# Quarter-wise means for the norms of two borders, and unread products on TensorE, in a two-block transformer kernel

## The diff under test

Three places differ. Before the first product, TensorE runs 21 products of the constant matrix with itself that nobody reads (`keep_warm`). At the border x2 and at the border after `w_o`, the sums over partitions come in four products (`quarter_sums`): the quarter q of the tokens lands on partitions 32q to 32q + 31, so that the roots are taken on a 128 x 128 tile, and four products with a matrix of 0 and 1/1024 (`to_rows`) spread them to a 128 x 512 bank. Sums of the first seven tiles are multiplied before the squares of the eighth are there, and those are added by products of their own. The diagonals and the memset of ones are gone, two loads of the small matrix are new, and unread products stand between the steps. At x2, ScalarE takes the root ahead of the plain square and of a weight split, and VectorE adds the last plain squares after two normed tiles.

```diff
     v[:, VEC["eps"]] = EPS
-    v[:, VEC["eps2"]] = EPS * EPS
+    v[:, VEC["eps_q"]] = EPS / D
+    v[:, VEC["eps2_q"]] = EPS * EPS / D
     v[:, VEC["one"]] = 1.0
...
     out["fold"] = (r[:, None] % 64 == r[None, :] % 64).astype(np.float32)
+    out["quarters"] = np.repeat(r[:, None] // (P // QB) == np.arange(QB)[None, :], P, axis=1).astype(np.float32) / D
     out["halves"] = ((r[:, None] // DH == r[None, :] // DH) / DH).astype(np.float32)
...
-        mean_yy, mean_uu, mean_xu, mean_xx = (b[:, 0:QB] for b in (c_bank, acc[1], acc[0], t_bank[0]))
-        tok_s, tok_m, tok_cm = (small[:, QB * i:QB * (i + 1)] for i in range(3))
-        ones, diag = ar(5)[:, 0:P], [ar(12), ar(13)]
+        QUARTER = P // QB
+        quarters = ar(1)
+        mean_yy, mean_uu, mean_xu, mean_xx = (b[:, 0:P] for b in (c_bank, t_bank[0], s_bank[0], s_bank[1]))
+        tok_s, tok_m, tok_cm = (ar(12)[:, P * i:P * (i + 1)] for i in range(3))
         row_s, row_cm = t_bank[1], s_bank[2]
+        tok_x2, mean_x2, row_x2 = ar(30)[:, 0:P], c_bank[:, 0:P], t_bank[1]
...
             pool.dma_start(fold_t[:, 0:P], d["fold"]).then_inc(rope_in, 16)
+            pool.dma_start(quarters, d["quarters"]).then_inc(quarters_in, 16)
...
                 pool.dma_start(early_raw[p], d["wearly"][:, p * PANEL:(p + 1) * PANEL]).then_inc(early_in, 16)
-
-            pool.wait_ge(merge_lo, KT - 1)
-            pool.memset(ones, 1.0).then_inc(ones_done, 1)
+            pool.dma_start(quarters, d["quarters"]).then_inc(quarters_in, 16)
...
                 return last
+
+            def keep_warm(n, dst):
+
+                for _ in range(n):
+                    nc.tensor.matmul(dst[:, 0:P], mean_sq[:], mean_sq[:], start=True, stop=True)
+
+            def quarter_sums(dst, src, first=True, last=True):
+                for q in range(QB):
+                    rows = slice(QUARTER * q, QUARTER * (q + 1))
+                    ins = nc.tensor.matmul(dst[rows, :], mean_sq[:, 0:QUARTER], src[:, P * q:P * (q + 1)], start=first,
+                                           stop=last, skip_group_check=True)
+                return ins
+
+            def to_rows(dst, tok):
+
+                for q in range(QB):
+                    cols = slice(P * q, P * (q + 1))
+                    ins = nc.tensor.matmul(dst[:, cols], quarters[:, cols], tok, start=(q == 0), stop=True,
+                                           skip_group_check=True)
+                return ins
...
+            pe.wait_ge(ones_set, 2)
+            keep_warm(21, c_bank)
             fox_step(0, 0, attend=False, late=False, start=True)
...
-            sum_squares("x2", PREP0["final"] + KT, ssum_g)
-
+            keep_warm(6, s_bank[2])
+
+            pe.wait_ge(prep_lo, PREP0["final"] + KT - 1)
+            quarter_sums(mean_x2, ssum_g, last=False)
+            pe.wait_ge(prep_hi, PREP0["final"] + KT)
+            quarter_sums(mean_x2, sq_g[(KT - 1) % 2], first=False).then_inc(norm_sum, 1)
+            keep_warm(3, s_bank[2])
+            pe.wait_ge(norm_rstd, NORM["x2"] + 1)
+            pe.wait_ge(quarters_in, 16)
+            to_rows(row_x2, tok_x2).then_inc(row_done, 1)
+            keep_warm(6, s_bank[2])
...
-            def token_means(dst, src, first=True, more=False):
-
-                for b in range(QB):
-                    ins = nc.tensor.matmul(dst[:, b:b + 1], src[:, b * P:(b + 1) * P], mean_sq[:, 0:1],
-                                           start=first and b == 0, stop=not more, skip_group_check=True)
-                return ins
-
-
+
+            pe.wait_ge(res_sum, KT)
+            quarter_sums(mean_xx, ssum_x).then_inc(mix_mean, 1)
             pe.wait_ge(prep_lo, PREP0["mix_y"] + KT - 1)
-            token_means(mean_yy, ssum, more=True)
+            quarter_sums(mean_yy, ssum, last=False)
+            pe.wait_ge(u_sum, KT - 1)
+            quarter_sums(mean_uu, ssum_u, last=False)
+            pe.wait_ge(xu_sum, KT - 1)
+            quarter_sums(mean_xu, ssum_xu, last=False)
             pe.wait_ge(prep_hi, PREP0["mix_y"] + KT)
-            token_means(mean_yy, sq[(KT - 1) % 2], first=False).then_inc(norm_sum, 1)
-            for sums, dst, src in ((u_sum, mean_uu, ssum_u), (xu_sum, mean_xu, ssum_xu), (res_sum, mean_xx, ssum_x)):
-                pe.wait_ge(sums, KT)
-                token_means(dst, src).then_inc(mix_mean, 1)
-            pe.wait_ge(ones_done, 1)
-            for i, row in enumerate((row_s, row_cm)):
-                for b in range(QB):
-                    pe.wait_ge(diag_done, QB * i + b + 1)
-                    ins = nc.tensor.matmul(row[:, b * P:(b + 1) * P], ones, diag[i][:, b * P:(b + 1) * P], start=(b == 0),
-                                           stop=True, skip_group_check=True)
-                ins.then_inc(row_done, 1)
+            quarter_sums(mean_yy, sq[(KT - 1) % 2], first=False).then_inc(norm_sum, 1)
+            pe.wait_ge(acc_free, FREE0["w_o"] + KT)
+            quarter_sums(mean_uu, sq_u[(KT - 1) % 2], first=False).then_inc(mix_mean, 1)
+            pe.wait_ge(xu_last, 1)
+            quarter_sums(mean_xu, x_u, first=False).then_inc(mix_mean, 1)
+            pe.wait_ge(norm_rstd, NORM["mix_y"] + 1)
+            pe.wait_ge(quarters_in, 32)
+            to_rows(row_s, tok_s).then_inc(row_done, 1)
+            keep_warm(4, up_bank[0])
+            pe.wait_ge(norm_rstd, NORM["cm"] + 1)
+            to_rows(row_cm, tok_cm).then_inc(row_done, 1)
+            keep_warm(6, up_bank[0])
...
-            def inverse_root(dst, mean, bias, done):
-
-                act.wait_ge(root_ln, roots.mark(act.activation(dst, mean, ACT.Ln, bias=bias)))
+            def inverse_root(dst, mean, bias, done, scale=1.0):
+
+                act.wait_ge(root_ln, roots.mark(act.activation(dst, mean, ACT.Ln, bias=bias, scale=scale)))
                 act.activation(dst, dst, ACT.Exp, scale=-0.5).then_inc(done, 1)
...
                 inverse_root(dst, c_bank[:], bias, norm_rstd)
+
+            def quarter_root(norm, dst, mean, bias=col("eps_q")):
+
+                act.wait_ge(norm_sum, norm + 1)
+                inverse_root(dst, mean, bias, norm_rstd, QUARTER ** -2)
...
                 act.activation(sq_g[s], x_tile(j), ACT.Square, scale=final_w[:, bass.ds(j, 1)]).then_inc(prep_hi, 1)
+                if isinstance(j, int) and j == KT - 1:
+
+                    quarter_root(NORM["x2"], tok_x2, mean_x2, col("eps2_q"))
                 act.activation(sq[s], x_tile(j), ACT.Square).then_inc(x_sq, 1)
...
             split(half0 + 1, 0, PANEL, None, early_hi[0])
-            root("x2", rstd, col("eps2"))
...
-            def to_diagonal(i, tok):
-                for b in range(QB):
-                    act.activation(diag[i][:, b * P:(b + 1) * P], ident[:], ACT.Copy, scale=tok[:, b:b + 1]).then_inc(diag_done, 1)
-
             t0 = TILE0["w_o"]
...
             act.wait_ge(early_lo_done, EARLY_W)
-            act.wait_ge(norm_sum, NORM["mix_y"] + 1)
-            inverse_root(tok_s, mean_yy, eps, norm_rstd)
-            act.wait_ge(norm_rstd, NORM["mix_y"] + 1)
-            to_diagonal(0, tok_s)
+            quarter_root(NORM["mix_y"], tok_s, mean_yy)
+            quarter_root(NORM["cm"], tok_cm, tok_m)
             split(up0 + 2, 1, PANEL, t0 + 8)
-            act.wait_ge(norm_sum, NORM["cm"] + 1)
-            inverse_root(tok_cm, tok_m, eps, norm_rstd)
-            act.wait_ge(norm_rstd, NORM["cm"] + 1)
-            to_diagonal(1, tok_cm)
             for k in range(KT):
...
             evac(KT - 1, 1)
-            sum_weighted(KT - 1, 1)
-            sum_plain(KT - 1, 1)
             split(half0 + 1, 0, early=(early_lo[0], early_hi[0]))
-            root_set("x2")
+            dve.wait_ge(row_done, 1)
+
+            dve.sem_inc(prep_lo, 1)
...
             for k in range(2):
-                normed(0, k, 1, rstd)
+                normed(0, k, 1, row_x2[:])
+            sum_plain(KT - 1, 1)
             for k in range(KT):
                 if k + 2 < KT:
-                    normed(0, k + 2, 1, rstd)
+                    normed(0, k + 2, 1, row_x2[:])
                 low_part(0, k, 0)
...
-                dve.wait_ge(prep_hi, j + (PREP0["mix_y"] + 1))
                 if j < KT - 1:
+                    dve.wait_ge(prep_hi, j + (PREP0["mix_y"] + 1))
                     dve.wait_ge(prep_lo, j + PREP0["mix_y"])
...
                     dve.wait_ge(xu_sum, j)
-                product = steps.mark(dve.tensor_tensor(x_u, x[:, j, :], ar(y_at + j), ALU.mult))
+                product = dve.tensor_tensor(x_u, x[:, j, :], ar(y_at + j), ALU.mult)
+                if j == KT - 1:
+                    product.then_inc(xu_last, 1)
+                    return
+                product = steps.mark(product)
                 dve.wait_ge(acc_free, j + (FREE0["w_o"] + 1))
...
-            dve.wait_ge(mix_mean, 1)
-            dve.tensor_tensor(tok_m, mean_uu, tok_s, ALU.mult).then_inc(prep_lo, 1)
+            part = 1.0 / QUARTER
             dve.wait_ge(mix_mean, 2)
```

(15 more changed lines are left out.)

## The computation

```python
def rms_norm(x, g):
    xf = x.astype(jnp.float32)
    y = xf * lax.rsqrt(jnp.mean(xf * xf, axis=-1, keepdims=True) + EPS)
    return (y * g.astype(jnp.float32)).astype(x.dtype)
...
    return rms_norm(x, final_norm_g)          # end of first_block
...
def second_block(x, c, ...):
        h = rms_norm_2(x, tm_pre_g[l]) * (1.0 + sc_t) + sh_t
        y = token_mixer(h, w_in[l], ..., w_o[l])      # ends in merged @ w_o
        x = x + g_t * rms_norm_2(y, tm_post_g[l])
        h = rms_norm_2(x, cm_pre_g[l]) * (1.0 + sc_c) + sh_c
        y = conv_ffn(h, ffn_w_up[l], ffn_dw_w[l], ffn_w_down[l])
        x = x + g_c * rms_norm_2(y, cm_post_g[l])
    return x
```

## Where the time went without the edit

| what | value |
|---|---|
| time, median of 3 runs | 2056.86 us (2053.86 to 2056.92) |
| the profiled execution's own time | 2054.82 us |
| its span | 2053.1 us |
| PE (TensorE) busy | 2008.8 us, 98% |
| DVE (VectorE) busy | 1121.8 us, 55% |
| ACT (ScalarE) busy | 791.7 us, 39% |
| chain of waits, one float32r product of 512 columns, 1680.10 to 1680.52 | 0.43 us |
| the same, 1682.98 to 1683.21 | 0.23 us |
| granted PE clock, 1190 to 1196 us / 1196 to 1198 us | 0.62 / 1.00 |
| granted PE clock, 1668 to 1670 us / 1670 to 1682 us / 1682 to 1684 us | 0.77 / 0.50 / 0.82 |
| float32 sum of squares over 512 tokens (a pair of instructions) at 1203.04 | 1.02 us |

### One profiled run, no edit

How to read it: one execution, slowest core, us unless ns; L and a number is a source line. 1 busy time by engine, 2 the same in 40 slices (tenths; PEclk the granted TensorE clock), 3 DMA queues, 4 the chain that set the end, 5 groups by cost and what they waited for, 6 DMA issues and landing times. The chain is left out here.

```text
span 2053.1 us, 27192 instructions
## 1 busy us (share of the span) xinstructions
PE 2008.8 (98%) x9266; PEld 1611.0 (78%) x9266; DVE 1121.8 (55%) x1645; ACT 791.7 (39%) x1220; POOL 19.2 (1%) x48
## 2 busy tenths in 40 slices
PE   8999999999998999999999989999999999999998
PEld 5777788888886677888888868768888888888887
DVE  5555446566655454543434569555444676564546
ACT  4444543232243344442322343355433444432322
POOL 0000000000000000000000000000000000000000
PEclk9999999999999999999999999999999989999999
DMA  4222235555522112222323223112223412223222
GB/s 152 85 86 86 72 102 184 189 200 185 205 98 71 48 46 63 94 99 92 102 92 112 82 84 101 62 52 73 83 93 101 134 52 72 97 98 102 93 97 87
DMA packets 60625, 206.60 MB, mean 101 GB/s; under 512 B 7084, under 2 KB 9660, under 8 KB 60560
## 3 DMA queue, kind: packets, MB, share of 16 engines
q1 hardware_dynamic: 57024, 195.46, 28.3%
q0 software_dynamic: 2384, 7.66, 1.6%
q10 hardware_dynamic: 1152, 2.62, 0.3%
HBM read 203.58 MB, written 2.13 MB: 100 GB/s over the span
## 5 line engine op out<-in xcount | busy, mean ns | idle before, releaser
L712 PE MATMUL bank<-b_hi,w_hi 128*128 128x512 f32 x2464 | 972.6, 395 | 17.7 <-DVE w_lo L2389 7.7
L714 PE MATMUL bank<-b_hi,w_lo 128*128 128x512 f32 x2464 | 962.3, 391 | 0.0
L713 PE MATMUL bank<-b_lo,w_hi 128*128 128x512 f32 x2464 | 962.1, 390 | 0.0
L2298 DVE TENSOR_TENSOR w_lo<-w_raw,w_hi 128x1024 fp32r<-128x1024 f32 (+2 forms) x320 | 383.1, 1198 | 359.7 <-ACT w_hi L1484 359.2
L712 PEld LDWEIGHTS bank<-b_hi,w_hi 128*128 128x128 f32 x2464 | 464.7, 189 | 126.4 <-issue 16.3
L714 PEld LDWEIGHTS bank<-b_hi,w_lo 128*128 128x128 f32 x2464 | 464.3, 188 | 97.6
L713 PEld LDWEIGHTS bank<-b_lo,w_hi 128*128 128x128 f32 x2464 | 464.7, 189 | 96.4 <-issue 2.4
L1484 ACT ACTIVATE w_hi<-w_raw 128x1024 fp32r<-128x1024 f32 (+2 forms) x320 | 330.1, 1032 | 335.5 <-PE bank L714 304.3
L2371 DVE TENSOR_TENSOR x<-bank,x 128x512 f32 (+1 forms) x80 | 55.2, 691 | 121.7 <-PE bank L714 114.1
L1706 ACT ACTIVATE arena<-arena 128x512 f32<-128x512 f32 x64 | 40.5, 633 | 199.1 <-DVE arena L2553 199.0
L3169 DVE SCALAR_TENSOR_TENSOR arena<-bank,vec,arena 128x511 f32<-128x511 f32 x88 | 65.7, 749 | 87.4 <-ACT arena L2195 82.1
(11 more groups left out here) (324 smaller groups left out, 1474.7 us busy)
## 6 DMA issues: line engine op xcount, KB each, us to landing
w_raw<-in_wstream SPq DMA_DIRECT2D x303, 512.0 KB, 3.4
arena<-in_ada SPq DMA_DIRECT2D x48, 512.0 KB, 3.5
w_raw<-in_wstream SPq DMA_DIRECT2D x16, 384.0 KB, 3.1
arena<-crow POOLq DMA_DIRECT2D x16, 256.0 KB, 4.8
w_raw<-in_wstream SPq DMA_DIRECT2D x12, 256.0 KB, 2.6
x<-in_xT ACTq DMA_DIRECT2D x4, 512.0 KB, 6.3
arena<-in_wearly POOLq DMA_DIRECT2D x4, 512.0 KB, 4.9
out_xT<-x SPq DMA_DIRECT2D x12, 128.0 KB, 1.7
```

The costliest lines, as they stand in the source:

```text
L712: nc.tensor.matmul(dst, whi, rhs_hi(k), start=(k == 0), stop=False)
L713: nc.tensor.matmul(dst, whi, rhs_lo(k), start=False, stop=False)
L714: last = nc.tensor.matmul(dst, wlo, rhs_hi(k), start=False, stop=(k == n - 1))
L2298: dve.tensor_tensor(lo, w_raw[slot][:, 0:width], hi.bitcast(F32), ALU.subtract).then_inc(w_lo_done, 1)
```

## On the chip

Run time stayed within half a per cent, down by 0.37%.

The changed kernel takes 2048.22 us (median of 17 runs; 16 of them lie between 2046.31 and 2049.85, one at 2054.13) against 2056.66 us for the kernel before. The medians differ by 8.4 us; the ratio of the runs is 0.9963, 95% interval 0.9956 to 0.9971, which is 7.6 us (6.0 to 9.0) less. Its profiled execution took 2047.79 us, with a span of 2045.9 us.

What follows compares the result with a forecast made beforehand. TensorE, busy 98% of the span, was taken to bound the kernel; only cold starts or waits could give time. Start -1.3, border after w_o -2.5 and x2 +0.2 made -3.6 us: 2053.2 us, range 2049.5 to 2056.8.

Steps and rivals of the forecast that it cites:

- the price of a group of sums: Border after w_o: each of seven groups of quarter sums costs 0.85 to 1.0 us, putting row_s near 1673.
- the norming 1.8 us sooner: Border after w_o: VectorE still scales, adds and norms after row_s, and starts norming about 1.8 us earlier.
- The start: Before the first product: unread products raise the clock, so the forget gates start about 1.3 us sooner; -1.3 us.
- Border x2: Shorter mean, but VectorE's weight split moves behind the root, so norming begins 0.9 us later; sum +0.2 us.
- a warm one: Border x2: if TensorE stays warm, the later norming is regained; -0.6 us.
- a cold one: Border x2: after about 2 us of idling TensorE may be cold again; +1.1 us.
- The clock after w_o: Border after w_o: a warm clock saves only 0.7 us more, as VectorE feeds one tile per 2.5 us.
- - 2.5: Border after w_o: norming about 1.8 us earlier and 0.7 us from a warm clock; -2.5 us.
- The way to the other side: Clock falls at both borders, unread products delay real ones: x2 and start cost 1.5 us each, w_o saves 1; about 2059.

## Afterwards

### Why the prediction had the direction right and the size wrong

**The main cause.** The kernel got 7.6 us faster (ratio 0.9963). The largest part is the wait between the last w_o product and the first hidden product, 13.50 us before and 8.15 after: 5.35 us. It got so short mainly because the four quarter products of a sum, each on 32 output partitions of its own, run beside each other: a group costs 0.26 us (40 instructions in 1.30 us), and four instructions that last 0.30 us each are done within 0.32. With the same products writing all 128 partitions they started 0.112 us apart, a group cost 0.92 us and the wait was 11.57 us; that is 3.42 of the 5.35 us. With the first product of a group writing all partitions and the other three crowded into one quarter of them, these three queued as well (0.109 us from start to start), a group cost 1.19 us and the wait was 13.45 us. The clock was at 1.00 through the whole wait in both. The other 1.93 us was not taken apart: the diagonals and one-column products are gone, the roots are taken on a tile a quarter as long, and the clock was at 0.50 for 9.8 us of the old wait.

With the sums 128 wide the whole gain was gone (ratio 0.9998), but not by the sums alone: at x2 the wait was 1.05 us longer than in the change, and the clock fell behind it, which took another 1.56 us.

**The step that failed: the price of a group of sums.** The prediction took each group at 0.85 to 1.0 us, as four products in a row, and so had the first row of roots near 1673 us and the norming 1.8 us sooner. It measured 0.26 us. The price for products in a row was right, as the sums 128 wide show (0.92 us); that they would run in a row was not. With sums that do cost 0.92 us the wait became 13.50 - 11.57 = 1.93 us shorter, about what was forecast; the other 3.42 us of the 5.35 are the mis-sized term. The Trainium skill, page "TensorE: Matmul & The Clock Gate", section "Why this matters for your kernels", says that matmuls with few output rows run concurrently when each output begins at a 32-partition strip of its own, and gives 2.38 times for three such tiles of 512 columns. The traces here agree: 0.92 over 0.26 is 3.5 times for four.

**The start: -1.3 us forecast, nothing measured.** The unread products were to let the forget-gate products start about 1.3 us sooner, and they did (14.80 against 16.10). But the sum of squares behind them waits for VectorE's additions (1.04 us of waiting), and the weight-panel product behind that began at 22.13 us against 22.12. In the three traces with unread products at the start it began at 22.09 to 22.17, in the four without at 22.03 to 22.44. The failed step was to take an earlier start of the gates as time; what bounded the stretch behind them was not looked up.

**Border x2: +0.2 us forecast, -1.83 measured.** Two errors. Norming was to begin 0.9 us later behind the moved weight split; it began 0.37 us earlier (5.86 us after the last feed-forward product, 6.23 before). In the trace before, the sum that the forecast started from took 2.07 us, since the clock had fallen to 0.50 just ahead of it; the quarter sums took 0.78. The cost of the moved split was there all the same: in the change norming starts as that split ends (1188.11 us and 1.22 us of length; norming at 1189.25). Where the old code ran its sum at full clock, in a run that changed nothing at x2, the sum took 1.13 us and norming began after 5.28 us, 0.58 us sooner than in the change. With sums of 0.92 us a group the first product behind the border came 0.67 us later than before. The second error is the clock. The prediction weighed a warm one (-0.6) against a cold one (+1.1): it stayed at 1.00, and from the first product to the end of the stage it took 12.28 us instead of 13.73. Without any unread products that stage took 21.74 us, as before the change (21.67), with the clock at 0.50. So at x2 the whole gain is the clock.

**The clock after w_o: -0.7 us forecast, -0.48 measured.** From the first hidden product to the end of the stage it was 23.64 us before and 23.16 after, so this term was near. Without unread products the clock fell just ahead of the first hidden product and was low for 5.9 us behind it (3.8 in the kernel before, where it had fallen 9.8 us ahead of that product); beside the run without them the unread products are worth 1.46 us.

**Sum.** Forecast -1.3 - 2.5 + 0.2 = -3.6 us; measured 0 - 5.83 - 1.83 = -7.66 us in the traces. The median of 2048.22 us lies below the range of 2049.5 to 2056.8. The way to the other side, unread products that delay the first real ones, was seen in small (first product at 8.12 us instead of 7.66) and cost nothing, as VectorE set the pace behind it.

### What to carry to other kernels

Sums over partitions on a waiting path can be cut by giving each slice of tokens its own quarter of the output partitions, so that the products run side by side and the functions behind them see a tile a quarter as long (a root function on it took 0.37 us, on the full tile 0.69); price such a group as one product, not as four. Unread products pay where the next real stage would start at the low clock (1.90 us at x2, 1.46 after w_o), and not where another engine sets the pace (nothing at the start) or where they stand in the chain itself (3.14 us lost in the old border after w_o, 16.64 against 13.50). They do not make the clock certain: with sums 128 wide it fell at x2 although they were there. A trace whose clock fell inside the stretch is a poor base for a price: the old sum at x2 took 2.07 us in one trace and 1.13 in another. Before an earlier start is counted as time, the next wait behind it must be read.

### What the runs showed of the hardware that was not expected

The clock can fall while TensorE is recorded as busy. With one-column products and unread ones mixed at the old border after w_o, TensorE was busy for all of every microsecond from 1665 to 1670, and the granted clock still went from 1.00 to 0.79 and 0.50.

The same wait can go with a fall of the clock in one trace and without one in another. Away from the change, near 622 us, both kernels wait about 2.0 us (2.03 and 2.04) ahead of the same product. The clock of the kernel before, then of the kernel after:

```profile
622.00:624.00 2.00, 1.45 (x6) 1.05 (x6) 0.49 (x1) 0.39 (x1) 0.00 (x0) 1.00 0.58 231
624.00:626.00 2.00, 2.00 (x9) 1.47 (x8) 1.28 (x2) 1.88 (x3) 0.00 (x0) 1.00 0.01 4
...
1318.00:1320.00 2.00, 2.00 (x6) 1.54 (x5) 1.62 (x4) 1.20 (x2) 0.00 (x0) 0.50 0.00 0
```

```profile
622.00:624.00 2.00, 1.48 (x4) 1.00 (x5) 0.46 (x1) 0.31 (x1) 0.00 (x0) 0.81 0.66 246
624.00:626.00 2.00, 2.00 (x5) 1.05 (x4) 1.23 (x1) 1.41 (x2) 0.00 (x0) 0.50 0.00 0
...
1318.00:1320.00 2.00, 2.00 (x10) 1.66 (x9) 1.89 (x4) 0.93 (x1) 0.00 (x0) 1.00 0.00 0
```

It fell in the kernel after near 624 us and in the kernel before near 1318 us, at about 1.6 us each; in this pair the two cancel. The wait near 622 us is 2.0 us in all seven traces. The clock fell there in the three kernels with unread products ahead of the first product, and in none of the four without, so the start of the kernel may decide it; with one trace of each this is not shown.

Such falls may be one source of the spread among runs of one kernel. Of 29 further runs of the kernel before, the four with a mean granted clock of 0.991 took 2052.14 to 2052.61 us and the seven with 0.988 took 2056.41 to 2056.91; where it fell in them is not on record. The Trainium skill, page "TensorE: Matmul & The Clock Gate", section "What's actually happening", says of a kernel's start that the number of products run at the low clock differs from run to run of the same kernel. These runs agree in that the mean clock differs between runs of one kernel, 0.988 to 0.991.

Products with 32 columns of weights that write the same quarter of the partitions are not cheaper than full ones: 1.19 us for one full and three narrow of them, against 0.92 us for four full ones, both at full clock. From start to start it is 0.109 us between narrow ones and 0.112 between full ones; the mixture is slower at each change between the two, 0.20 us, and between its two full instructions, 0.21. Why a change costs more was not tried.
